# A hybrid decoder layer on eight cores: own second chunk laid out backwards, key tiles of the dilated attention regrouped

**Profiler page.** The page is one execution under the profiler, slowest core; times in us unless marked ns, Lnnn a source line. Parts: engine busy times, 40 slices in busy tenths (PEclk is TensorE's granted clock), DMA queues, the critical chain, the costliest instruction groups (busy, mean ns, idle before and its releaser), DMA issues.

```text
span 699.7 us, 17110 instructions; the slowest of 8 cores (695.3 to 699.7 us)
## 1 busy us (share of the span) xinstructions
PE 667.1 (95%) x5358; PEld 621.5 (89%) x5358; DVE 443.7 (63%) x999; ACT 384.7 (55%) x837; POOL 190.4 (27%) x242
## 2 busy tenths in 40 slices
PE   4699999999999999999999999989999999999995
PEld 3699999998889988888888997889999999998994
DVE  1965555552545445766766757797676767779634
ACT  2744444434536266677677689855555555566542
POOL 0122222220001200000000018474353433469320
PEclk9899999999999999999999999999999999999998
DMA  8557997356886534416306002753213030303102
GB/s 219 174 176 240 275 316 267 144 180 219 256 222 205 169 114 144 144 55 151 144 17 189 25 13 91 238 206 125 103 42 122 24 125 21 145 1 122 62 1 85
DMA packets 32310, 97.46 MB, mean 139 GB/s; under 512 B 3080, under 2 KB 17696, under 8 KB 26960
## 3 DMA queue, kind: packets, MB, share of 16 engines
q1 hardware_dynamic: 32224, 96.37, 43.3%
HBM read 73.47 MB, written 23.28 MB: 138 GB/s over the span
## 4 chain that ended last, share of the span: by engine, by line
PE 84%; DVE 5%; ACT 4%; issue 3%; DMA 2%; DVEq 0%; SPq 0%; ACTq 0%; POOL 0%; POOLq 0%
PE z L1472 22%; PE z L1473 20%; PE z L1474 20%; PE g L1518 4%; PE sc L1591 2%; DMA a_vn<-d_v 2%; PE sc L1575 1%; PE sc L1648 1%; PE o L1679 1%; PE g L1561 1%; PE g L1546 1%; PE sc L1695 1%; PE o L1722 1%; DVE f_cum L1216 1%; DVE x_raw L1167 1%
## 5 line engine op out<-in xcount | busy, mean ns | idle before, releaser
L1472 PE MATMUL z<-h_hi,w_hi 128*128 128x256 f32 (+1 forms) x934 | 273.5, 293 | 0.0
L1473 PE MATMUL z<-h_lo,w_hi 128*128 128x256 f32 (+1 forms) x934 | 264.1, 283 | 0.0
L1474 PE MATMUL z<-h_hi,w_lo 128*128 128x256 f32 (+1 forms) x934 | 264.0, 283 | 0.0
L1472 PEld LDWEIGHTS z<-h_hi,w_hi 128*128 128x128 f32 x934 | 177.6, 190 | 8.2 <-issue 6.2
L1473 PEld LDWEIGHTS z<-h_lo,w_hi 128*128 128x128 f32 x934 | 177.8, 190 | 0.1
L1474 PEld LDWEIGHTS z<-h_hi,w_lo 128*128 128x128 f32 x934 | 177.4, 190 | 0.0
L1472 PE MATMUL z<-w_hi,h_hi 128*128 128x384 f32 (+1 forms) x272 | 92.2, 339 | 0.8 <-ACT kfar L946 0.8
L1474 PE MATMUL z<-w_hi,h_lo 128*128 128x384 f32 (+1 forms) x272 | 91.2, 335 | 0.0
L1473 PE MATMUL z<-w_lo,h_hi 128*128 128x384 f32 (+1 forms) x272 | 91.1, 335 | 0.0
L1167 DVE SCALAR_TENSOR_TENSOR x_raw<-x_raw,par_sb,x_rs 128x128 f32<-128x128 f32 (+1 forms) x128 | 52.3, 480 | 25.1 <-ACT x_rs L905 25.1
L839 POOL TENSOR_TENSOR f_e<-f_e,f_l 128x256 f32<-128x256 f32 (+1 forms) x48 | 39.2, 817 | 90.5 <-ACT f_e L987 90.5
(11 more groups left out here) (293 smaller groups left out, 1191.6 us busy)
## 6 DMA issues: line engine op xcount, KB each, us to landing
h_hi<-d_hi SPq DMA_DIRECT2D x13, 1024.0 KB, 6.6
h_lo<-d_lo SPq DMA_DIRECT2D x13, 1024.0 KB, 8.9
w_big<-w SPq DMA_DIRECT2D x22, 512.0 KB, 6.4
x_raw<-x SPq DMA_DIRECT2D x15, 512.0 KB, 8.0
d_hi<-h_hi SPq DMA_DIRECT2D x7, 1024.0 KB, 8.1
d_lo<-h_lo SPq DMA_DIRECT2D x7, 1024.0 KB, 9.5
wo_raw<-wo SPq DMA_DIRECT2D x9, 512.0 KB, 3.3
d_v<-v_st SPq DMA_DIRECT2D x16, 192.0 KB
```

Of the source, the lines that this page charges most:

```text
L1472: mm(dst, a_hi, b_hi, start=start, stop=False)
L1473: mm(dst, a_hi, b_lo, start=False, stop=False)
L1474: return mm(dst, a_lo, b_hi, start=False, stop=stop)
```

**Starting point.**

| | us |
|---|---|
| Time, median of 3 runs | 701.32 (701.18 to 701.46) |
| Span of the profiled execution (slowest core) | 699.7 |
| Spans of the 8 cores | 695.3 to 699.7 |
| TensorE matmul busy | 667.1 (95%) |
| VectorE busy | 443.7 (63%) |
| ScalarE busy | 384.7 (55%) |
| GpSimd busy | 190.4 (27%) |

**Task.**

```python
def hybrid_layer(x, kv_buf, ...):          # D_MODEL 1024, SEQ 2048, all float32
    h = rmsnorm(x, norm_g)
    z = h @ w_in                            # qa ka va ga | xb gb | qc fc ic gc
    # A: 6 heads of 64, dilated windows (window, dilation)
    DILATED = ((128, 1), (512, 4), (2048, 16))
    branches = [dilated_branch_prompt(qa, ka, va, w, r) for (w, r) in DILATED]
    o_a = combine_by_denominator(branches) * silu(ga)
    # B: depthwise causal convolution of width 4, then a gated linear recurrence
    hb, h_last = rg_lru(causal_conv(x_pad, conv_w, conv_b), h0, ...)
    o_b = hb * silu(gb)
    # C: 6 heads, 128 keys x 64 values, forget gate g = exp(logf)
    oc, s_fin = hgrn2(q, 1.0 - g, v, log(g), s0)
    y = x + concat([o_a, o_b, rms(oc) * silu(gc)]) @ w_out

def hgrn2(...):                             # chunk by chunk, bcum = cumsum(logf)
    decay = exp(where(causal, bcum[t] - bcum[s], -inf))
    attn  = einsum('bhtd,bhtsd,bhsd->bhts', q, decay, k)
    o     = (q * exp(bcum)) @ state + attn @ v
    state = exp(bcum[-1]) * state + (k * exp(bcum[-1] - bcum)).T @ v
```

**Modification.** Attention: the near range shrinks from 768 to 384 keys. A query block now has 128 queries in groups of 32 that share two classes (positions modulo 16, eight apart); for each class a tile of 128 far keys holds its 104 far keys of the same class, and 24 keys of the class four away, which cover the window of dilation 4. Scores have 384 + 256 columns for each head where they had 768 + 160. The value tile `a_vf` has 128 rows and is loaded by five transfers where it was one; with `a_vn` that makes six for a head pair. Recurrence: the core's second chunk of 128 positions is stored backwards, so that at each level the key part of one chunk and the query part of the other fall in the same columns; one product of the two chunks holds both chunks' pairs, and the mask has a transposed half. What needs true order (scan, convolution, cumulative sums, final outputs) reads it backwards. The own scan of forget logarithms becomes three, the query copy, the own key handling and two gating multiplies are split, and three levels of each head get separate small operations for the sample's 8 positions.

```diff
@@ -39,16 +39,17 @@
 
 
 CLS = DILATED[2][1]
-FAR = PRE - DILATED[1][0]
+FAR = PRE - DILATED[0][0]
 FC = FAR // CLS
+MID = (PRE - DILATED[1][0]) // CLS
 NEAR = SEQ - FAR
 QI = OWN // CLS
-FARW = 2 * FC
-SW = NEAR + FARW
+PAIRS = CLS // 2
+KIN = CLS // DILATED[1][1]
+SW = NEAR + 2 * P
 QT = OWN // P
 NBLK = NH * QT
 NPR = NCH * QT
-NFAR = 512
...
-    a_vf, a_mask = sb("a_vf", [FC, CLS, P]), sb("a_mask", [P, QT, SW])
-    a_s, a_pt = [sb("a_s0", [P, SW])], [sb(f"a_pt{x}", [P, 4, P]) for x in range(2)]
+    a_vf, a_mask = sb("a_vf", [P, CLS, P]), sb("a_mask", [P, QT, SW])
+    a_s, a_pt = [sb("a_s0", [P, SW])], [sb(f"a_pt{x}", [P, NEAR // P, P]) for x in range(2)]
...
+    a_cols = [(0, NEAR), (NEAR, SW)]
...
     tile3 = lambda t, n: t[:, 0:n].rearrange("p (j t) -> p j t", t=P)
     ri = lambda t: t.rearrange("p (i r) -> p r i", r=CLS)
+    half_i = lambda half: slice(half * QI // 2, (half + 1) * QI // 2)
+
+    def classes(t, half, r0, n):
+
+        return ri(t)[:, r0:r0 + n, :] if half == 0 else ri(t)[:, ::-1, :][:, r0:r0 + n, :]
+
+    pairs_of = lambda t: t.rearrange("p (b a i) -> p b a i", a=2, i=QI)
     lev_n = lambda l: NO if HALVES[l] <= NT // 2 else OWN
-    lev3 = lambda t, l: t[:, 0:lev_n(l)].rearrange("p (c w) -> p c w", w=2 * HALVES[l])
+    end3 = lambda t, l: t[:, OWN:NO].rearrange("p (c w) -> p c w", w=2 * HALVES[l])
+
+    def both(t, at, step, l, row=NO, every=1):
+
+        return bass.AP(t[:].tensor, at, [[row, P], [step, 2], [2 * HALVES[l], P // (2 * HALVES[l])], [every, HALVES[l]]])
+
     h_stored = lambda r, upto: 32 * len([g for g in range(upto) if g % 2 == r])
...
             c = slice(c * P, (c + 1) * P)
-            dma(a_vf[:], d_v[0:FAR, c].rearrange("(i r) d -> i r d", r=CLS)).then_inc(S["av_in"], 16)
+            dma(a_vf[0:FC], d_v[0:FAR, c].rearrange("(i r) d -> i r d", r=CLS)).then_inc(S["av_in"], 16)
+            mid = d_v[MID * CLS:FAR, c].rearrange("(i r) d -> i r d", r=CLS)
+            for r in range(0, CLS, KIN):
+                kin = r ^ KIN
+                dma(a_vf[FC:P, r:r + KIN, :], mid[:, kin:kin + KIN, :]).then_inc(S["av_in"], 16)
             dma(a_vn[:], d_v[FAR:SEQ, c].rearrange("(j p) d -> p j d", p=P)).then_inc(S["av_in"], 16)
...
                 i, hs = NL * h + l, HALVES[l]
                 if i >= LEVS:
                     pool.wait_ge(S["g_done"], g_use[("hp", (i - LEVS) // NL, (i - LEVS) % NL)] + 1)
-                b, c, d = lev3(h_cum, l), lev3(h_rel, l), lev3(h_lev[i % LEVS], l)
-                border = b[:, :, hs - 1:hs].to_broadcast([P, lev_n(l) // (2 * hs), hs])
-                V.tensor_tensor(d[:, :, hs:], b[:, :, hs:], border, ALU.subtract)
-                V.tensor_tensor(d[:, :, :hs], border, c[:, :, :hs], ALU.subtract).then_inc(S["h_diff"], 1)
+                d = h_lev[i % LEVS]
+                border = both(h_cum, hs - 1, P + 1, l, every=0)
+                if lev_n(l) == NO:
+                    b, c, e = end3(h_cum, l), end3(h_rel, l), end3(d, l)
+                    edge = b[:, :, hs - 1:hs].to_broadcast([P, NT // (2 * hs), hs])
+                    V.tensor_tensor(e[:, :, hs:], b[:, :, hs:], edge, ALU.subtract)
+                    V.tensor_tensor(e[:, :, :hs], edge, c[:, :, :hs], ALU.subtract)
+                V.tensor_tensor(both(d, P + hs, -hs, l), both(h_cum, hs, P - hs, l), border, ALU.subtract)
+                V.tensor_tensor(both(d, 0, hs, l), border, both(h_rel, 0, P + hs, l), ALU.subtract).then_inc(S["h_diff"], 1)
...
                     c, g = e["c"], e["g"]
-                    if g < FAR // OWN:
-                        A(kfar[:, c, :, g * QI:(g + 1) * QI], ri(z[:, 0:OWN]), ACT.Copy).then_inc(S["k_out"], 1)
-                    else:
-                        A(knear[:, c, e["t0"] - FAR:e["t0"] - FAR + n], z[:, 0:n], ACT.Copy).then_inc(S["k_out"], 1)
+                    far = min(max(FAR - e["t0"], 0), n)
+                    if far:
+                        i0 = e["t0"] // CLS
+                        ins = A(kfar[:, c, :, i0:i0 + far // CLS], ri(z[:, 0:far]), ACT.Copy)
+                    if far < n:
+                        at = e["t0"] + far - FAR
+                        ins = A(knear[:, c, at:at + n - far], z[:, far:n], ACT.Copy)
+                    ins.then_inc(S["k_out"], 1)
                 elif kind == "q":
-                    A(qT[:, e["c"], 0:OWN].rearrange("p (r i) -> p r i", r=CLS), ri(z[:, 0:OWN]), ACT.Copy)
+                    for half in range(2):
+                        for a in range(2):
+                            A(pairs_of(qT[:, e["c"], 0:OWN])[:, :, a, half_i(half)], classes(z[:, half * P:(half + 1) * P], half, a * PAIRS, PAIRS), ACT.Copy)
...
+                    if e["g"] == NG:
+                        A(l_pad[u % 2][:, 3:3 + P], z[:, 0:P], ACT.Copy)
+                        A(l_pad[u % 2][:, 3 + P:], z[:, OWN - 1:P - 1:-1], ACT.Copy)
+                    else:
+                        A(l_pad[u % 2][:, 3:], z[:, 0:OWN], ACT.Copy)
...
-                keep = cut[:, 0:n] if own else ones[:, 0:1].to_broadcast([P, n])
-                V.tensor_tensor_scan(cum[:, 0:n], keep, f_e[u % 2][:, 0:n], 0.0, ALU.mult, ALU.add).then_inc(S["f_cum"], 1)
+                runs = (slice(0, P), slice(OWN - 1, P - 1, -1), slice(OWN, NO)) if own else (slice(0, n),)
+                for c in runs:
+                    logs = f_e[u % 2][:, c]
+                    keep = ones[:, 0:1].to_broadcast([P, logs.shape[1]])
+                    ins = V.tensor_tensor_scan(cum[:, c], keep, logs, 0.0, ALU.mult, ALU.add)
+                ins.then_inc(S["f_cum"], 1)
                 dve.wait_ge(S["f_cum"], u + 1)
                 dve.wait_ge(S["f_rel"], u + 1)
                 if u >= 2:
                     dve.wait_ge(S["f_turned"], u - 1)
                 if own:
-                    for t0, w in f_tiles(e):
+                    for (t0, w), last in zip(f_tiles(e), (P - 1, P, NO - 1)):
                         c = slice(t0, t0 + w)
-                        ins = STT(out=kd[:, c], in0=cum[:, c], scalar=cum[:, t0 + w - 1:t0 + w], in1=rel[:, c],
+                        ins = STT(out=kd[:, c], in0=cum[:, c], scalar=cum[:, last:last + 1], in1=rel[:, c],
                                   op0=ALU.subtract, op1=ALU.add)
                     ins.then_inc(S["f_nd"], 1)
                 else:
@@ -1266,20 +1302,28 @@
                 dve.wait_ge(S["zeroed"], 5)
                 if k == "hd" and h:
                     dve.wait_ge(S["o_done"], o_nth[("ho", h - 1)])
...
                     V.copy_predicated(h_attn[:NT, OWN:NO], m[:NT, 0:NT], bank(s)[:NT, OWN:NO])
-                V.copy_predicated(tile3(h_attn, OWN), m.unsqueeze(1).to_broadcast([P, 2, P]), tile3(bank(s), OWN)).then_inc(S["h_take"], 1)
+                if k == "hd":
+                    ins = V.copy_predicated(tile3(h_attn, OWN), m.unsqueeze(1).to_broadcast([P, 2, P]), tile3(bank(s), OWN))
+                else:
+                    ins = V.copy_predicated(tile3(h_attn, OWN), lmask[:, l], bank(s)[:, 0:P].unsqueeze(1).to_broadcast([P, 2, P]))
+                ins.then_inc(S["h_take"], 1)
             elif k == "hx":
                 h, l = s[1:]
                 i, hs = NL * h + l, HALVES[l]
                 dve.wait_ge(S["h_lexp"], i + 1)
-                d, q = lev3(h_lev[i % LEVS], l), lev3(hq[:, h, :], l)
-                TT(d[:, :, hs:], d[:, :, hs:], q[:, :, hs:], ALU.mult).then_inc(S["h_lq"], 1)
+                d = h_lev[i % LEVS]
+                if lev_n(l) == NO:
+                    e, q = end3(d, l), end3(hq[:, h, :], l)
+                    TT(e[:, :, hs:], e[:, :, hs:], q[:, :, hs:], ALU.mult)
+                moving = both(d, P + hs, -hs, l)
+                TT(moving, moving, both(hq, h * NO + hs, P - hs, l, row=NH * NO), ALU.mult).then_inc(S["h_lq"], 1)
...
-                    TT(mix[:, 3 + c, :], mix[:, 3 + c, :], l_h[:], ALU.mult).then_inc(S["l_scan"], 1)
+                    for to, at in ((slice(0, P), slice(0, P)), (slice(P, OWN), slice(OWN - 1, P - 1, -1)), (slice(OWN, NO), slice(OWN, NO))):
+                        ins = TT(mix[:, 3 + c, to], mix[:, 3 + c, to], l_h[:, at], ALU.mult)
+                    ins.then_inc(S["l_scan"], 1)
...
-                    V.tensor_copy(pt[:, 0:2 * P], turned[:, 0:2 * P])
-                    V.tensor_copy(pt[:FC, 2 * P:4 * P], turned[:FC, 2 * P:4 * P]).then_inc(S["a_t1"], 1)
-                else:
-                    V.tensor_copy(pt, turned).then_inc(S["a_t1"], 1)
+                w = a_cols[s[2]][1] - a_cols[s[2]][0]
+                V.tensor_copy(pt[:, 0:w], turned[:, 0:w]).then_inc(S["a_t1"], 1)
...
-                dst = ri(mix[:, c, 0:OWN])[:, qt * (P // QI):(qt + 1) * (P // QI), :]
-                TT(dst, O[:, 0:P].rearrange("p (r i) -> p r i", i=QI), dst, ALU.mult).then_inc(S["a_mix"], 1)
+                b0, nb = qt * PAIRS // QT, PAIRS // QT
+                for half in range(2):
+                    for a in range(2):
```

(82 more changed lines are left out.)

26 lines of the change are left out of this document (10 added, 16 removed).

**Predicted.** The prediction took TensorE to bound both changed stages, so removed matmul time comes off nearly one for one: 701.3 - 12 (attention) - 8 (recurrence) + 4 (loads) = 685.5 us, range 679 to 693.

**Outcome.** The edit saved 1.7% of the run time.

| | before | after |
|---|---|---|
| Time, median, us | 701.36 (701.18 to 701.46) | 688.60 (687.66 to 690.14) |
| Ratio, with its 95% interval | | 0.9825 (0.9811 to 0.9839) |
| Span of the profiled execution, us | 699.7 | 688.5 |
| Spans of the 8 cores, us | 695.3 to 699.7 | 681.2 to 688.5 |
| TensorE matmul busy, us | 667.1 | 649.7 |

The change makes the kernel 12.8 us faster. Busy time of TensorE falls by 17.4 us, more than the time does, and the cores end 7.3 us apart where they ended 4.4 us apart.

A forecast was written before the change was run, and what follows sets the result against it.

The forecast's parts named there:

- 12 us from the attention: Attention, six query blocks: near scores save 0.95 us, turns 0.73, value products 0.77; far scores add 0.4; net about 2.0 each.
- 8 us from the recurrence: Halving levels: one 128x128 product goes at each of 42 levels, 0.185 us each, 8 us of TensorE time.
- 4 us for loads: Near-value load, behind five transfers instead of one with less work hiding it: 2 us back for each of the last two head pairs.
- the added small operations lie on engines with room: Recurrence levels: the added small operations fit on engines that have room, so no time was counted back for them.
- The strongest way to the other side: Levels: a longer GpSimd, ScalarE, VectorE chain stalls TensorE 0.5 us at 42 levels; with doubled load waits, near 705 us; slower 0.04.

**Why the time fell by 12.8 us, and which terms of the forecast missed.**

**The main cause.** The kernel is bound by TensorE, and the change takes matmuls away. The forecast said so, gave 685.5 us with a range of 679 to 693, and 688.6 us was measured. Two stretches tell the halves apart: the attention's, from the first attention score to the first product of the halving levels, and that of the level products, from the first of them to the last. Each half of the change by itself shortened its own stretch. The new attention alone took 692.3 us, with 206.7 us in the attention's stretch instead of 215.8 and the level products at 184.3 us as before. The new recurrence alone took 695.5 us, with the level products at 177.4 us and the attention's stretch at 216.3. And with the remaining level product done twice, nothing else changed, the kernel took 697.3 us, 8.7 us more. The forecast sum, 12 us from the attention and 8 us from the recurrence less 4 us for loads, came out as 10.9, 7.2 and 5.3 us: 701.4 - 10.9 - 7.2 + 5.3 = 688.6 us. The first two are medians of the stretches over the cores, with no wait for the near values; the third is the time that went when that wait was taken away.

**Attention, forecast 12 us, measured 10.9.** The forecast priced one block of queries by rows of the old trace. By the new timeline near scores fell from 1.69 to 0.84 us, turns from 1.93 to 1.28, near-value products from 1.51 to 0.81; far scores grew by 0.2 us, where 0.4 was allowed, and far-value products by 0.04. Net 2.0 us a block, 12 us for six: the matmul work was priced right as a sum, with the terms up to 0.2 us too large, gains and loss alike. The busy time says the same: with the near values loaded first, TensorE is busy for 198.9 us of this stretch on core 5, where it was 210.8 us before, and idle for 5.0 us, where it was 4.9. What the sum did not have is half clock behind a wait for GpSimd at the end of the convolution. That wait is 0.6 us before, 2.0 us after, 2.0 us with the attention alone too, and 0.6 us with the recurrence alone: TensorE gets there earlier, GpSimd does not. With the near values first, the two cores that keep their full clock there need 203.9 us, 11.8 us less than before; the other six lose about 1.1 us, and the median is 204.9 us, 10.9 us less.

**Recurrence, forecast 8 us, measured 7.2, by two errors that nearly cancel.** The forecast counted 0.37 us for a level's four records, up to the start of the next projection, and so 0.185 us for one product. The projection behind also starts its second matmul later: from the first level record to that second matmul it was 0.57 us (563.73 to 564.30) and is 0.35 us (613.86 to 614.21). So a product is worth 0.22 us, 0.23 where the sample's product follows, and 42 of them 9.4 us. The run with each product done twice agrees: 8.3 us more in the stretch, and 0.8 us less of waiting. Against that, the forecast said that the added small operations lie on engines with room and so counted nothing back; this step failed. At the end of the stretch these engines have no room. TensorE waits there for VectorE to copy the turned keys of the forget gates: 0.9 us in the whole stretch before, 2.8 us on core 3 after, with a full clock. That is most of the 2.2 us between 9.4 and 7.2. Behind the longest of these waits, 1.6 us, seven cores show half clock, 0.91 as the mean of 620 to 640 us on core 7, or 1.8 us of lost clock; but they need the same time as core 3, 177.0 to 177.1 us, though core 3 has none, because they then wait less at a later group (0.2 us on core 7, 1.06 on core 3). So here the half clock cost nothing. The forecast took the room from 550 to 600 us, where GpSimd is busy for 19.31 of 50 us; at 619 to 625 us of the changed kernel it is busy for all of it. With 24 small GpSimd operations left out the wait was still 1.4 us and the stretch 0.5 us shorter, so the added pieces are a small part. The wait hangs mostly, by the traces, on a VectorE scan of 0.69 us that takes 2.74 us beside a GpSimd operation of 2.40 us; that pair was there before, hidden behind more matmul time. No run took it apart. The Trainium skill, page "SBUF — State Buffer", section "SBUF: two separate sides", calls the port pair that the two engines share an exclusive lock: for a VectorE operation with two inputs in SBUF and a GpSimd operation that reads SBUF, whichever starts first holds it for its whole instruction, and the other blocks. The trace agrees: the scan starts 0.20 us behind the GpSimd operation and ends at 625.19 us, 0.54 us after it.

**Load, forecast 4 us back, measured 5.3: a second step that missed.** The forecast saw that five transfers would stand ahead of the near values, and put 2 us on each of two head pairs. In fact one pair waits and the other does not at all. The four small transfers hold the issuing queue for 8.57 us on core 7, so the near values are issued 9.5 us behind the first of the far values instead of 1.2, and TensorE waits 1.8 to 4.6 us by core, where it waited at most 1.2. The forecast also left out what a wait costs beyond itself. The core with 4.3 us of wait has a mean granted clock of 0.86 over the 24 us around it, between the two levels of 2.4 and 1.2 GHz, which is 3.4 us more; the core with 1.8 us of wait stays at 1.00. Here the half clock is paid in full: 203.9 us, the attention's stretch with neither wait nor half clock, and 4.3 and 3.4 us make 211.6 us, which is what core 7 needs. With the near values issued first and waited for on their own, this wait and the half clock behind it are gone on all cores, and the kernel took 683.3 us, 5.3 us less than the change as it stands. It is not the whole 7.7 us, because six cores then show the half clock behind the convolution's wait, about 1.1 us, which core 7 did not have there. The Trainium skill, page "TensorE: Matmul & The Clock Gate", section "Part 1: The HAM clock gate", says that recent activity of the engine sets its clock, and that idle time takes it to half. The trace agrees so far that in these stretches the clock fell only behind waits; but the same wait of 2.0 us left half clock on some cores and a full clock on others.

**The spread of cores.** The time is that of the slowest core. The median core gained 14.0 us (697.2 to 683.2), the slowest 11.2 us (699.7 to 688.5). The four cores with value waits of 4.0 us and more are the four that end last; core 7, the very last, also came to the first score 2.9 us later than the median core (249.3 against 246.4 us). With the near values first the cores lie within 4.9 us, not 7.3.

**The strongest way to the other side** in the forecast was that the chain of the other engines would hold TensorE by 0.5 us at each of 42 levels. It did so only at the end of the stretch, by 1.9 us in all.

**Left open.** The two halves apart give 15.2 us against 12.8 together; with the intervals of the three ratios this is barely clear of noise, if at all. The value wait is longer with both halves of the change (1.8 to 4.6 us, a mean of 3.3 over the cores; 3.0 and 3.1 in the two other profiles with the same attention and the same layout) than with the attention alone (0.7 to 3.8 us, a mean of 2.3, in one profile). Whether the recurrence's layout lengthens that load, and why it would, was not found.

**What to carry to other kernels.**

Where one engine is nearly full, work taken from it comes off the time nearly one for one, here 10.9 of 12 us and 7.2 of 9.4 us; price it from the start of the group to the second instruction behind it, since the first one overlaps. Then look at each thing that this engine used to arrive at late: loads, and results of engines that were hidden behind it. When a load is split in pieces, issue first what is wanted first, on a semaphore of its own: here the order of one small load was worth 5.3 us, because a wait of 4 us also cost 3.4 us of half clock. Before half clock is counted as lost time, compare a core that has it with one that has not: where another engine set the pace, at the end of the level products, it cost nothing.

**What the runs showed of the hardware.**

- Four transfers of 48 KB, issued back to back behind two of 1,024 KB and one of 832 KB, held the queue for 8.57 us on core 7 and 6.55 us on core 3 (9.67 us with the near values ahead of them, 3.29 us at the next head pair, where the two of 1,024 KB do not stand ahead). That they are short there because less was under way is argued, not tested.
- A wait can cost clock beyond itself. At the value wait of one run, 1.8 us cost no clock, 1.9 to 2.9 us came with 0.93 over 24 us (1.7 us more), 4.0 to 4.6 us with 0.86 (3.4 us more). The length alone does not decide it: behind the same wait of 2.0 us at the end of the convolution, two cores of that run show half clock and six do not, and with the near values first it is six and two.
- Backward reads cost next to nothing where the traces show them: a level's large GpSimd difference had a median of 468 ns where the forward one had 465, and ScalarE's copy of 128 columns took 267 ns backward and 258 forward.
